# Four more raw weight buffers between head 4 and the merge, and freed memory used from its last reader on

## The chip, the cores and the metric

The kernel runs on the 8 cores of one Trainium2 chip. Each core computes 128 of the 1024 output rows (one query block) and reads all weights by itself; the cores do not talk to one another. The metric is the device time of the slowest core in microseconds (us). Engines of a core: PE (TensorE, matrix products; it loads its stationary operand in a queue of its own, PEld), DVE (VectorE), ACT (ScalarE), POOL (GpSimd), SP (SyncE, which here only issues DMAs), and 16 DMA engines.

## What is computed

One layer, all in f32:

```python
xn = rmsnorm(h, norm_mix_g); proj = xn @ w_in            # u (pool channels), q, k, v
y_a = multiscale_pool(u, w_pool_group, pool_scale) @ w_a_proj   # windows 2/4/8/16, minus the token
y_b = diff_attention(q, k, v, rel_bias, lam, ...) @ w_b_proj    # 8 heads, two softmax maps each
g_a, g_b = split(sigmoid(xn @ w_gate + b_gate))
h = h + (g_a * y_a + g_b * y_b) @ w_out
h = h + cross_attention(rmsnorm(h), rmsnorm(mem), w_cq, w_ckv, w_co)   # 4 heads, 256 memory rows
h = h + square(relu(rmsnorm(h) @ w_ff1)) @ w_ff2                 # hidden 4096
return rmsnorm(h, final_norm_g)
```

## The kernel before

Each f32 product is made of three products in the fp32r type: with a = a_hi + a_lo and b = b_hi + b_lo, PE adds a_hi b_hi, a_hi b_lo and a_lo b_hi in one PSUM bank (lines 860 to 862). So each weight and each activation is split first: a high part is a copy in fp32r (POOL for the earlier weights, line 789; ACT for the later ones, from the second ck load on, line 1246), the low part is the difference, always on DVE (line 1622).

Weights come in units of 512 KB, 170 in all, in the order in which PE uses them: keys, values and gates for the heads; then ck (keys of the cross-attention), u (the pool channels of w_in, eight units), b (w_b_proj, eight), mix (w_pool_group, two), a (w_a_proj), out, cq, cv, co, up, down. A unit goes through one raw buffer ("slot", w_raw, 4 KB in each partition), then into a pair w_hi and w_lo. SP issues the loads of all units in order (`load_units`, line 693). Before a load it waits until the slot is free: either the split of the unit that was in the slot before is done (it waits for the semaphore w_lo), or, for a slot's first use at a place that another tensor held, a named step of PE is done (tensor_done). SP does nothing else meanwhile, so a load that waits holds up all behind it; head h's bias tile, the pooled rows and the residual go through the same queue. Line 752 and what follows sets between which bias tiles units are loaded.

Which slot a unit gets is planned ahead by `_slots` (line 369). `RAW_POOLS` (line 389) lists groups of slots: first slot, how many, from which unit, to which unit (not included), and the PE step that must be done before the first use. Of the slots that exist for a unit the planner takes the one that is free earliest, counted in PE steps. `FIRST["b", 0]` is the number of the first unit of b's first half, `("attend", 7)` the step in which the last head's probabilities meet the values. The slots lie at places that other tensors use at other times: slot 4 in the own rows' transposed input, slots 10 to 13 where the values and the memory's transpose lie (64 KB), slot 18 at the bias tile.

The order of the instructions on PE, ACT, DVE and POOL is written out by hand. ACT and DVE each make parts of weights some units ahead of PE (`high_for`, `split_for`), in fixed places between their other work; an instruction that waits there for a load holds up the activations behind it. A PE step that needs an activation's columns waits for ACT's high and DVE's low part. At the end of the attention PE runs: the last head, ck, u, transposes of the heads ("heads"), transposes of u ("u cols"), b's first half, mix, b's second half, a, and then the merge of both branches. `head_square` (line 1325) sums the squares of a head's output on ACT and leaves the squares themselves in a scratch tile (`OSQ`, line 466).

Of the kernel before, what the change touches and what calls it, by code (L numbers as in the profile page):

```python
# [31 lines left out]
P = 128  # L32
S = 1024
D = 1024
KT = D // P
ST = S // P
HALF = 512
HEADS = 8
# [13 lines left out]
KB = 1024  # L52
# [12 lines left out]
C_X, C_OWN, C_MEM, C_H1, C_H2, C_H3, C_SUB = 0, 8, 10, 12, 14, 16, 19  # L65
# [5 lines left out]
FIRST = {}  # L71
# [297 lines left out]
def _slots(pools, free):  # L369
# [14 lines left out]
END = len(UNITS)  # L384
# [4 lines left out]
RAW_POOLS = [  # L389
    (0, 4, 0, END, None),  # L390
    (5, 2, 0, END, None),
    (4, 1, FIRST["k", HEADS - 1], END, ("scores", 6, 0)),
    (7, 1, FIRST["b", 1], END, ("heads", 1)),
    (8, 2, FIRST["ck", 3], END, ("merged", 1)),
    (10, 4, FIRST["b", 0], FIRST["cv", 0] + 4, ("attend", HEADS - 1)),
    (14, 4, FIRST["up", 2] + 1, END, ("cv", 1, 3)),
    (18, 1, FIRST["up", 0] + 4, END, ("cross probs", 1)),
    (19, 2, FIRST["up", 2] + 5, END, ("cross out", 1)),
# [7 lines left out]
    (8, 2, FIRST["co", 0] + 4, END, ("cross scores", 1)),  # L406
    (10, 2, FIRST["up", 0], END, ("cross out", 1)),
]
RAW_SLOTS = 21


def _split_at(u):
# [19 lines left out]
def build(nc, t, out):  # L432
    ctx = ExitStack()
    with ctx:
        origin = (nc.sbuf_base + 63) // 64 * 64

        def at(name, shape, offset, dt=F32):
            n = 4
            for s in shape[1:]:
                n *= s  # L440
            assert origin + offset + n <= nc.sbuf_top, name
            return nc.alloc_sbuf_tensor_at(name, shape, dt, offset=origin + offset)
# [20 lines left out]
        WA = at("window_a", [P, KT // 2, XW], 100 * KB)  # L463
        EDGE = at("pooled_edge", [P, KT // 2, HALO], 100 * KB + 2304)
        FIXA = at("edge_factors", [P, GROUPS, HALO], 100 * KB + 2560)
        OSQ = at("head_squared", [P, P], 103 * KB)
        WB = at("window_b", [P, KT // 2, XW], 72 * KB)
        PB = at("pooled_staged", [P, 2, KT // 2 * P], 76 * KB)

# [26 lines left out]
        offset_of = {}  # L496

        def keep(name, shape, dt=F32):
            nonlocal o
            offset_of[name] = o  # L500
            n = 4
            for s in shape[1:]:
                n *= s
            tensor = at(name, shape, o, dt)
            o += (n + 31) // 32 * 32
            return tensor
# [5 lines left out]
        XR = keep("own_t", [P, KT, XW])  # L512
        XOH = XTH[:, 1, :, HALF - P:]
        XOL = XTL[:, 1, :, HALF - P:]
        for i in range(2):
            keep(f"spare_{i}", [P, KT, P])

# [10 lines left out]
        O = keep("attn_out", [P, HEADS, P])  # L528
# [5 lines left out]
        SS = keep("sum_squares", [P, NSTAT])  # L534
# [7 lines left out]
        RL = keep("exp_recips", [P, HEADS, 2])  # L542
# [10 lines left out]
        FLIP = keep("flip", [P, P])  # L553

        for start, count in ((offset_of["own_t"], 1), (offset_of["spare_0"], 2), (offset_of["attn_out"], 1),
                             (offset_of["gates"], 2), (64 * KB, 4), (32 * KB, 4), (104 * KB, 1), (114 * KB, 2)):
            for i in range(count):
                WR.append(at(f"w_raw_{len(WR)}", [P, KT * P], start + i * slot_bytes))

# [17 lines left out]
        def sem(name):  # L577
            return ctx.enter_context(nc.semaphore(name))
# [3 lines left out]
        bank_free = [sem(f"bank_free_{b}") for b in range(8)]  # L582
        w_loaded = [sem(f"w_loaded_{i}") for i in range(RAW_SLOTS)]
        w_hi = sem("w_hi")
# [35 lines left out]
        own_t = sem("own_t")  # L620
# [225 lines left out]
        def _(pe):  # L846
# [12 lines left out]
            def product(acc, ah, al, bh, bl, start, stop):  # L859
                mm(acc, ah, bh, start=start, stop=False)  # L860
                mm(acc, ah, bl, start=False, stop=False)  # L861
                return mm(acc, al, bh, start=False, stop=stop)  # L862
# [110 lines left out]
            def gate(part):  # L973
                for j in range(2):
                    acc = fill(("gate", part // 2)) if part % 2 + j == 0 else PS[BANK["gate", part // 2][0]]
                    wh, wl = unit(FIRST["gate", part, j])
                    for i in range(2):
                        k = 4 * (part % 2) + 2 * j + i
                        ins = product(acc, XOH[:, k, :], XOL[:, k, :], wh[:, i, :], wl[:, i, :], k == 0, k == KT - 1)
                    ins.then_inc(tensor_done, 1)  # L980
# [23 lines left out]
            def sum_squares(half):  # L1004

                acc = fill(("x squares", half))
                pe.wait_ge(x_summed, 3 * (half + 1))
                for i in range(4):
                    c = half * HALF + i * P
                    ins = mm(acc[:, i:i + 1], XRSTD[:, c:c + P], ONES[:, 0:1], start=True, stop=True)  # L1010
                ins.then_inc(tensor_done, 1)

            def rstd_rows(half):

                acc = fill(("x rows", half))
                pe.wait_ge(x_diagonals, half + 1)
                mm(acc, ONES[:], XDIAG[half][:], start=True, stop=True).then_inc(tensor_done, 1)

            def q_heads(i):
                wait_taken("q", i)  # L1020
                flipped(("q heads", i), QN[:], i)
# [18 lines left out]
            sum_squares(1)  # L1040
            half("q", 0, (XOH, XOL))
            rstd_rows(1)
            v_job(0, 3)
            pe.wait_ge(flip_loaded, 16)
            q_heads(0)
            half("q", 1, (XOH, XOL))

# [180 lines left out]
        def _(act):  # L1228
# [29 lines left out]
            def square(what, src, out, column, scale=1.0):  # L1258
                if SQUARED[what] > 1:

                    act.wait_ge(squared, SQUARED[what] - 1)
                A(out, src, ACT.Square, scale=scale, accum_out=column).then_inc(squared, 1)
# [61 lines left out]

            def head_square(h):
                act.wait_ge(*in_sbuf("attend", h))
                square(("head", h), O[:, h, :], OSQ[:], SS[:, C_SUB + h:C_SUB + h + 1], scale=RL[:, h, 0:1])

            act.dma_start(COLS[:], t["columns"]).then_inc(columns_loaded, 16)

# [124 lines left out]
            h = HEADS - 1  # L1455
# [90 lines left out]
            for i in range(2):  # L1546
# [7 lines left out]
                for cl in range(2):  # L1554
                    c = 2 * i + cl
                    ins = A(NAT[1][:, c * CDH:(c + 1) * CDH], PS[bank][:, cl * CDH:(cl + 1) * CDH], ACT.Copy,
                            scale=CRL[:, c:c + 1])
# [560 lines left out]
```

## Time and profile before

| | |
|---|---|
| runs | 518.82, 519.39, 576.36 us; median 519.39 us |
| the profiled execution | 516.75 us |
| its span (first to last instruction), slowest core | 514.9 us; 509.3 to 514.9 us over the cores |
| PE busy | 486.5 us, 94% |
| DVE, ACT, POOL busy | 367.2, 284.8, 86.8 us |
| DMA | 106.87 MB, 208 GB/s over the span |

Times in rows count from the core's first instruction. A row of a timeline gives the start, the duration, the engine, the line, the operation and what it writes and reads; in brackets the time that the engine stood idle before it and what ended that. SP's rows are issues of DMAs, not the transfers; consecutive issues of one line and matrix are joined, and their duration then reaches from the first issue to the end of the last. DMA share is the mean busy share of the 16 DMA engines.

### The profile page before, as it was taken

The numbers are of one execution on the slowest core, as the hardware profiler recorded it, in microseconds if no ns is written. First come the engines' busy times: TensorE is split into PE (matmuls) and PEld (weight loads), VectorE is DVE, ScalarE is ACT, GpSimd is POOL, SyncE is SP. The second block draws the span as 40 slices with busy tenths as digits, with TensorE's granted clock in tenths as the row PEclk, the third lists the DMA queues.
The fourth block names the chain that finished last, engine by engine and source line by source line (L and its number), as shares of the span: only waits on it lengthen the run. The fifth ranks groups of instructions, "written<-read, shape, count | busy, mean of one in ns | idle before, by whom it ended". The sixth has DMA issues, their size and how long they took to land.

```text
span 514.9 us, 7271 instructions; the slowest of 8 cores (509.3 to 514.9 us)
## 1 busy us (share of the span) xinstructions
PE 486.5 (94%) x2810; PEld 423.2 (82%) x2810; DVE 367.2 (71%) x465; ACT 284.8 (55%) x424; POOL 86.8 (17%) x64
## 2 busy tenths in 40 slices
PE   0899999999999999999999997999999999999994
PEld 0688878899888998889989986888888878888883
DVE  0879996783366525671079986989876589987992
ACT  1872353331243113752255887767777479998771
POOL 0203332252141602440122100000100001000130
PEclk9999999999999999999999998999999999999998
DMA  7984607441165514484059799999999799999961
GB/s 181 330 242 108 197 4 217 114 159 64 25 200 156 173 42 89 121 226 137 1 146 324 181 311 306 304 336 301 315 299 316 223 323 313 293 339 294 319 231 41
DMA packets 65347, 106.87 MB, mean 208 GB/s; under 512 B 3321, under 2 KB 25210, under 8 KB 65058
## 3 DMA queue, kind: packets, MB, share of 16 engines
q1 hardware_dynamic: 63874, 103.98, 67.0%
q10 hardware_dynamic: 1440, 2.45, 1.3%
q8 instruction: 22, 0.36, 0.3%
q14 instruction: 11, 0.09, 0.0%
HBM read 103.75 MB, written 2.66 MB: 207 GB/s over the span
## 4 chain that ended last, share of the span: by engine, by line
PE 68%; DVE 14%; issue 5%; DMA 5%; ACT 3%; SPq 2%; POOL 1%; POOLq 0%; DVEq 0%; ACTq 0%
PE bank L860 19%; PE bank L862 19%; PE bank L861 19%; DVE w_lo L1622 8%; PE transpose_banks L885 3%; DMA w_raw<-in_w_b_proj 3%; PE bank L946 2%; DMA w_raw<-in_w_in 2%; SPq L713 2%; PE score_banks L931 1%; PE score_banks L930 1%; POOL natural L841 1%; PE score_banks L860 1%; DVE x_t_squared L1687 1%; PE score_banks L862 1%
## 5 line engine op out<-in xcount | busy, mean ns | idle before, releaser
L1622 DVE TENSOR_TENSOR w_lo<-w_raw,w_hi 128x1024 fp32r<-128x1024 f32 x170 | 206.9, 1258 | 16.6 <-POOL w_hi L789 12.9
L1246 ACT ACTIVATE w_hi<-w_raw 128x1024 fp32r<-128x1024 f32 x128 | 128.6, 1053 | 20.3 <-DMA w_raw<-in_w_ff 6.1
L860 PE MATMUL bank<-w_hi,x_t_hi 128*128 128x256 f32 (+1 forms) x288 | 86.8, 301 | 0.0
L861 PE MATMUL bank<-w_lo,x_t_hi 128*128 128x256 f32 (+1 forms) x288 | 84.9, 295 | 0.0
L862 PE MATMUL bank<-w_hi,x_t_lo 128*128 128x256 f32 (+1 forms) x288 | 84.9, 295 | 0.0
L789 POOL TENSOR_SCALAR w_hi<-w_raw 128x1024 fp32r<-128x1024 f32 x38 | 46.8, 1238 | 127.5 <-PE bank L862 97.7
L860 PE MATMUL bank<-x_t_hi,w_hi 128*128 128x512 f32 x128 | 52.0, 406 | 16.7 <-DVE x_t_lo L1679 15.4
L860 PEld LDWEIGHTS bank<-w_hi,x_t_hi 128*128 128x128 f32 x288 | 55.1, 191 | 2.4 <-issue 1.1
L861 PEld LDWEIGHTS bank<-w_lo,x_t_hi 128*128 128x128 f32 x288 | 55.1, 191 | 1.6 <-issue 0.5
L862 PEld LDWEIGHTS bank<-w_hi,x_t_lo 128*128 128x128 f32 x288 | 55.1, 191 | 1.3
L1759 DVE CUSTOM_DVE_ANT_0 scores<-score_banks,bias_tile 128x1024 f32<-128x1024 f32 x16 | 19.6, 1225 | 50.4 <-PE score_banks L931 49.9
L862 PE MATMUL bank<-x_t_hi,w_lo 128*128 128x512 f32 x128 | 50.8, 397 | 0.0
L861 PE MATMUL bank<-x_t_lo,w_hi 128*128 128x512 f32 x128 | 50.8, 397 | 0.0
L860 PE MATMUL bank<-w_hi,act_t_hi 128*128 128x512 f32 (+1 forms) x120 | 47.4, 395 | 3.4 <-DVE act_t_lo L1663 2.3
L1308 ACT ACTIVATE values<-bank,rstd 128x256 f32<-128x256 f32 x32 | 13.3, 472 | 61.4 <-PE bank L862 60.8
L862 PE MATMUL bank<-w_hi,act_t_lo 128*128 128x512 f32 (+1 forms) x120 | 46.3, 386 | 0.0
L861 PE MATMUL bank<-w_lo,act_t_hi 128*128 128x512 f32 (+1 forms) x120 | 46.1, 385 | 0.0
L860 PEld LDWEIGHTS bank<-x_t_hi,w_hi 128*128 128x128 f32 x128 | 24.7, 193 | 23.0 <-DVE w_lo L1622 15.4
L1314 ACT ACTIVATE scores<-scores,neg_max 128x1024 f32<-128x1024 f32 x16 | 18.4, 1153 | 28.5 <-DVE neg_max L1759 28.5
L833 POOL TENSOR_TENSOR rstd<-variance,lambda_parts 128x1 f32<-128x1 f32 (+1 forms) x4 | 6.0, 1491 | 163.3 <-DVE variance L1656 147.5
L1296 ACT ACTIVATE keys_hi_lo<-bank 64x512 fp32r<-64x512 f32 x16 | 9.5, 592 | 39.8 <-DVE bank L1713 39.8
L860 PEld LDWEIGHTS bank<-w_hi,act_t_hi 128*128 128x128 f32 x120 | 22.7, 189 | 9.4 <-DVE act_t_lo L1663 2.5
(217 smaller groups left out, 953.8 us busy)
## 6 DMA issues: line engine op xcount, KB each, us to landing
w_raw<-in_w_ff SPq DMA_DIRECT2D x64, 512.0 KB, 11.8
w_raw<-in_w_in SPq DMA_DIRECT2D x32, 512.0 KB, 9.6
w_raw<-in_w_gate SPq DMA_DIRECT2D x16, 512.0 KB, 10.4
w_raw<-in_w_ckv SPq DMA_DIRECT2D x16, 512.0 KB, 13.8
x_t<-in_x_keys_t SPq DMA_DIRECT2D x8, 512.0 KB, 11.8
bias_tile<-row_scratch SPq DMA_DIRECT2D x8, 512.0 KB, 6.7
w_raw<-in_w_b_proj SPq DMA_DIRECT2D x8, 512.0 KB, 13.9
w_raw<-in_w_a_proj SPq DMA_DIRECT2D x8, 512.0 KB, 13.5
```

Source lines behind the costliest of these rows:

```text
L713: sp.dma_start(XT[half][:, 2 * i:2 * i + 2, :], rows.rearrange("(k p) n -> p k n", p=P)).then_inc(x_loaded[4 * half + i], 16)
L789: nc.gpsimd.tensor_scalar(WH[slot][:], WR[RAW[u][0]][:], 1.0, 1.0, ALU.mult, ALU.mult).then_inc(w_hi, 1)
L860: mm(acc, ah, bh, start=start, stop=False)
L861: mm(acc, ah, bl, start=False, stop=False)
L862: return mm(acc, al, bh, start=False, stop=stop)
L885: ins = nc.tensor.transpose(bank[:, c:c + n], tile, IDN[0:n, 0:n])
L946: ins = mm(acc[:, 0:P], AT[:, i, :], VS[:, 2 * i + h % 2, :], start=(i == 0), stop=(i == ST - 1))
L1246: A(WH[slot][:], WR[RAW[high][0]][:], ACT.Copy).then_inc(w_hi_act, 1)
L1308: ins = A(VS[:, 2 * n:2 * n + 2, :], tiles(PS[BANK["v", pair, j][0]])[:, 2 * i:2 * i + 2, :], ACT.Copy, scale=RS[:, C_X + n:C_X + n + 1])
L1314: A(PM[:, m, :], PM[:, m, :], ACT.Exp, scale=-1.0, bias=NM[:, h % 2, m:m + 1], accum_out=LS[:, h, m:m + 1]).then_inc(exp_done, 1)
L1622: V.tensor_tensor(WL[slot][:], WR[RAW[split][0]][:], WH[slot][:].bitcast(F32), ALU.subtract).then_inc(w_lo, 1)
L1759: signal_free(V.tensor_tensor_reduce(out=PM[:, m, :], in0=SC[:, :], in1=BT[:], scale=-(DH ** -0.5), scalar=3e38, op0=ALU.add, op1=ALU.min, ...
```

## The change

The groups of slots are changed. Three slots are added and one existing place gets an earlier use:

- slot 21, at 100 KB, where the trailing sums of the pooling lay until head 4: units from the last value pair on, up to the first mix unit
- slots 22 and 23, at 80 KB, where the keys lie until the last scores: units from u's second group on, up to b
- slot 18, at the bias tile: used already from b up to the second cv half, and then again from `up` on as before

Four existing slots wait for the last reader of their place instead of a later common step: slot 4 from the last value pair on, after the second scores of head 4 (before: from the last keys on, after the first scores of head 6); slots 12 and 13, where the memory's transpose lies, from u's last group on and after the first ck step's second half (before: from b on and after the last head's attend). Slots 10 and 11 stay as they were. Since the place at 100 KB is reused, the squares of heads 4 to 7 go into a second scratch tile behind slot 4.

```diff
--- before.py
+++ after.py
@@ -389,10 +389,14 @@
 RAW_POOLS = [
     (0, 4, 0, END, None),
     (5, 2, 0, END, None),
-    (4, 1, FIRST["k", HEADS - 1], END, ("scores", 6, 0)),
+    (4, 1, FIRST["v", 3], END, ("scores", 4, 1)),
+    (21, 1, FIRST["v", 3], FIRST["mix", 0], ("scores", 4, 1)),
+    (22, 2, FIRST["u", 1], FIRST["b", 0], ("scores", HEADS - 1, 1)),
     (7, 1, FIRST["b", 1], END, ("heads", 1)),
     (8, 2, FIRST["ck", 3], END, ("merged", 1)),
-    (10, 4, FIRST["b", 0], FIRST["cv", 0] + 4, ("attend", HEADS - 1)),
+    (10, 2, FIRST["b", 0], FIRST["cv", 0] + 4, ("attend", HEADS - 1)),
+    (12, 2, FIRST["u", 3], FIRST["cv", 0] + 4, ("ck", 0, 1)),
+    (18, 1, FIRST["b", 0], FIRST["cv", 1], ("probs", HEADS - 1, 1)),
     (14, 4, FIRST["up", 2] + 1, END, ("cv", 1, 3)),
     (18, 1, FIRST["up", 0] + 4, END, ("cross probs", 1)),
     (19, 2, FIRST["up", 2] + 5, END, ("cross out", 1)),
@@ -406,7 +410,7 @@
     (8, 2, FIRST["co", 0] + 4, END, ("cross scores", 1)),
     (10, 2, FIRST["up", 0], END, ("cross out", 1)),
 ]
-RAW_SLOTS = 21
+RAW_SLOTS = 24
 
 
 def _split_at(u):
@@ -463,7 +467,7 @@
         WA = at("window_a", [P, KT // 2, XW], 100 * KB)
         EDGE = at("pooled_edge", [P, KT // 2, HALO], 100 * KB + 2304)
         FIXA = at("edge_factors", [P, GROUPS, HALO], 100 * KB + 2560)
-        OSQ = at("head_squared", [P, P], 103 * KB)
+        OSQ = [at("head_squared_0", [P, P], 103 * KB)]
         WB = at("window_b", [P, KT // 2, XW], 72 * KB)
         PB = at("pooled_staged", [P, 2, KT // 2 * P], 76 * KB)
 
@@ -512,6 +516,7 @@
         XR = keep("own_t", [P, KT, XW])
         XOH = XTH[:, 1, :, HALF - P:]
         XOL = XTL[:, 1, :, HALF - P:]
+        OSQ.append(at("head_squared_1", [P, P], offset_of["own_t"] + 4 * KT * P))
         for i in range(2):
             keep(f"spare_{i}", [P, KT, P])
 
@@ -553,7 +558,8 @@
         FLIP = keep("flip", [P, P])
 
         for start, count in ((offset_of["own_t"], 1), (offset_of["spare_0"], 2), (offset_of["attn_out"], 1),
-                             (offset_of["gates"], 2), (64 * KB, 4), (32 * KB, 4), (104 * KB, 1), (114 * KB, 2)):
+                             (offset_of["gates"], 2), (64 * KB, 4), (32 * KB, 4), (104 * KB, 1), (114 * KB, 2),
+                             (100 * KB, 1), (80 * KB, 2)):
             for i in range(count):
                 WR.append(at(f"w_raw_{len(WR)}", [P, KT * P], start + i * slot_bytes))
 
@@ -1324,7 +1330,7 @@
 
             def head_square(h):
                 act.wait_ge(*in_sbuf("attend", h))
-                square(("head", h), O[:, h, :], OSQ[:], SS[:, C_SUB + h:C_SUB + h + 1], scale=RL[:, h, 0:1])
+                square(("head", h), O[:, h, :], OSQ[h // 4][:], SS[:, C_SUB + h:C_SUB + h + 1], scale=RL[:, h, 0:1])
 
             act.dma_start(COLS[:], t["columns"]).then_inc(columns_loaded, 16)
```

No unit is loaded in another order; what a unit's load waits for changes. The first place is SP between the bias tile of head 7 and the loads of b: the pooled rows, the second ck unit's last load, the first u loads, the residual, and the other u loads. The number behind w_raw_ is the slot. Before:

```order
L764 DMA pooled_75<-pooled_scratch 128x4096 [waits pooled_stored_1,pooled_stored_0,tensor_done]
L706 DMA w_raw_4_159<-in_w_ckv 128x4x256 [waits tensor_done]
L706 DMA w_raw_1_106<-in_w_in 128x4x256 [waits w_lo]
L706 DMA w_raw_2_107<-in_w_in 128x4x256 [waits w_lo]
L706 DMA w_raw_3_108<-in_w_in 128x4x256 [waits w_lo]
L706 DMA w_raw_5_160<-in_w_in 128x4x256 [waits w_lo]
L769 DMA residual_100<-in_x_own 128x1024 [waits k_scaled]
L706 DMA w_raw_0_105<-in_w_in 128x4x256 [waits w_lo]
L706 DMA w_raw_6_161<-in_w_in 128x4x256 [waits w_lo]
L706 DMA w_raw_4_159<-in_w_in 128x4x256 [waits w_lo]
L706 DMA w_raw_1_106<-in_w_in 128x4x256 [waits w_lo]
```

With the change:

```order
L770 DMA pooled_75<-pooled_scratch 128x4096 [waits pooled_stored_1,pooled_stored_0,tensor_done]
L712 DMA w_raw_4_160<-in_w_ckv 128x4x256 [waits w_lo]
L712 DMA w_raw_6_162<-in_w_in 128x4x256 [waits w_lo]
L712 DMA w_raw_21_177<-in_w_in 128x4x256 [waits w_lo]
L712 DMA w_raw_0_106<-in_w_in 128x4x256 [waits w_lo]
L712 DMA w_raw_1_107<-in_w_in 128x4x256 [waits w_lo]
L775 DMA residual_100<-in_x_own 128x1024 [waits k_scaled]
L712 DMA w_raw_2_108<-in_w_in 128x4x256 [waits w_lo]
L712 DMA w_raw_3_109<-in_w_in 128x4x256 [waits w_lo]
L712 DMA w_raw_22_178<-in_w_in 128x4x256 [waits tensor_done]
L712 DMA w_raw_23_179<-in_w_in 128x4x256 [waits tensor_done]
```

The second u load has slot 21 instead of slot 2, and the last two wait for a PE step (the last scores, in slots 22 and 23) instead of the splits of units that were in slots 4 and 1.

The second place is SP behind it: b's first four loads, the two of mix, b's second four and a's first. Before:

```order
L706 DMA w_raw_10_165<-in_w_b_proj 128x2x512 [waits tensor_done]
L706 DMA w_raw_11_166<-in_w_b_proj 128x2x512 [waits tensor_done]
L706 DMA w_raw_12_167<-in_w_b_proj 128x2x512 [waits tensor_done]
L706 DMA w_raw_13_168<-in_w_b_proj 128x2x512 [waits tensor_done]
L706 DMA w_raw_2_107<-in_w_pool_group 128x4x256 [waits w_lo]
L706 DMA w_raw_3_108<-in_w_pool_group 128x4x256 [waits w_lo]
L706 DMA w_raw_5_160<-in_w_b_proj 128x2x512 [waits w_lo]
L706 DMA w_raw_0_105<-in_w_b_proj 128x2x512 [waits w_lo]
L706 DMA w_raw_6_161<-in_w_b_proj 128x2x512 [waits w_lo]
L706 DMA w_raw_7_162<-in_w_b_proj 128x2x512 [waits tensor_done]
L706 DMA w_raw_4_159<-in_w_a_proj 128x2x512 [waits w_lo]
```

With the change:

```order
L712 DMA w_raw_5_161<-in_w_b_proj 128x2x512 [waits w_lo]
L712 DMA w_raw_4_160<-in_w_b_proj 128x2x512 [waits w_lo]
L712 DMA w_raw_12_168<-in_w_b_proj 128x2x512 [waits tensor_done]
L712 DMA w_raw_13_169<-in_w_b_proj 128x2x512 [waits tensor_done]
L712 DMA w_raw_18_174<-in_w_pool_group 128x4x256 [waits tensor_done]
L712 DMA w_raw_6_162<-in_w_pool_group 128x4x256 [waits w_lo]
L712 DMA w_raw_10_166<-in_w_b_proj 128x2x512 [waits tensor_done]
L712 DMA w_raw_11_167<-in_w_b_proj 128x2x512 [waits tensor_done]
L712 DMA w_raw_0_106<-in_w_b_proj 128x2x512 [waits w_lo]
L712 DMA w_raw_1_107<-in_w_b_proj 128x2x512 [waits w_lo]
L712 DMA w_raw_2_108<-in_w_a_proj 128x2x512 [waits w_lo]
```

The first two loads of b wait for splits of ck units instead of the last head's attend, the next two for the first ck step; the mix loads use slots 18 and 6 and not the slots of the second and third u unit; b's second half begins in slots 10 and 11, and its last load waits for a split instead of the transposes of the heads.

## Rows read from the trace of the kernel before

**Rows 1.** The view by core: span and mean granted TensorE clock.
```profile
core 0: 509.3 us, clock 0.996
...
core 4: 514.9 us, clock 0.994
...
core 7: 514.8 us, clock 0.994
```

**Rows 2.** Busy time by stretch, core 4: columns in the first row.
```profile
core 4: us, PE busy (x) PEld busy (x) DVE busy (x) ACT busy (x) POOL busy (x), PEclk, DMA share, GB/s
...
280.00:288.00 8.00, 8.00 (x72) 8.00 (x70) 7.63 (x10) 5.81 (x9) 0.00 (x0) 1.00 0.76 244
288.00:296.00 8.00, 8.00 (x69) 8.00 (x68) 7.54 (x11) 6.56 (x10) 2.51 (x1) 1.00 0.81 182
296.00:304.00 8.00, 7.51 (x64) 7.34 (x63) 6.94 (x9) 7.39 (x9) 0.00 (x0) 1.00 0.99 310
304.00:320.00 16.00, 12.68 (x69) 10.73 (x69) 11.78 (x12) 12.13 (x15) 0.00 (x0) 0.92 1.00 311
320.00:340.00 20.00, 19.98 (x102) 16.73 (x101) 19.36 (x22) 13.35 (x15) 0.00 (x0) 0.98 0.97 315
...
380.00:400.00 20.00, 20.00 (x113) 17.36 (x112) 14.41 (x20) 15.09 (x25) 0.00 (x0) 1.00 0.90 292
```

**Rows 3.** Timeline, core 4, PE: start, us, operation; idle before, who ended it.
```profile
312.63 0.36 PE L860 MATMUL bank<-w_hi,act_t_hi 128*128 128x256 f32 x1 [1.07 <-DVE w_lo L1622]
...
316.55 0.39 PE L860 MATMUL bank<-w_hi,act_t_hi 128*128 128x256 f32 x1 [2.25 <-DVE act_t_lo L1663]
```

**Rows 4.** Timeline, core 4, ACT: making high parts of late loads.
```profile
309.08 1.06 ACT L1246 ACTIVATE w_hi<-w_raw 128x1024 fp32r<-128x1024 f32 x1 [0.82 <-DMA w_raw<-in_w_pool_group]
...
311.39 1.06 ACT L1246 ACTIVATE w_hi<-w_raw 128x1024 fp32r<-128x1024 f32 x1 [0.76 <-DMA w_raw<-in_w_b_proj]
314.23 1.06 ACT L1246 ACTIVATE w_hi<-w_raw 128x1024 fp32r<-128x1024 f32 x1 [1.78 <-DMA w_raw<-in_w_b_proj]
```

**Rows 5.** SyncE's waits, core 4, 261.5 to 300 us: total, times, longest.
```profile
SPq L706 <- DVE w_lo L1622: 25.9, 9, 6.4
```

**Rows 6.** Timeline, DVE, last head's output: cores 0, 4 and 7 in turn.
```profile
285.77 0.29 DVE L1779 TENSOR_SCALAR attn_out<-bank 128x128 f32<-128x128 f32 x1
...
288.31 0.28 DVE L1779 TENSOR_SCALAR attn_out<-bank 128x128 f32<-128x128 f32 x1
...
289.51 0.28 DVE L1779 TENSOR_SCALAR attn_out<-bank 128x128 f32<-128x128 f32 x1
```

**Rows 7.** Timeline, core 4, SyncE: issues of weight loads, joined by matrix.
```profile
262.40 13.67 SPq L706 DMA_DIRECT2D w_raw<-in_w_in  x4
...
279.33 9.46 SPq L706 DMA_DIRECT2D w_raw<-in_w_in  x4
288.83 4.24 SPq L706 DMA_DIRECT2D w_raw<-in_w_b_proj  x4
...
295.74 8.38 SPq L706 DMA_DIRECT2D w_raw<-in_w_b_proj  x4
```

**Rows 8.** Timeline, core 4, DVE: last scores read, and two splits.
```profile
276.93 1.23 DVE L1759 CUSTOM_DVE_ANT_0 scores<-score_banks,bias_tile 128x1024 f32<-128x1024 f32 x1
...
281.58 1.22 DVE L1622 TENSOR_TENSOR w_lo<-w_raw,w_hi 128x1024 fp32r<-128x1024 f32 x1
...
292.79 1.22 DVE L1622 TENSOR_TENSOR w_lo<-w_raw,w_hi 128x1024 fp32r<-128x1024 f32 x1
```

**Rows 9.** Timeline, core 4, DVE near the end.
```profile
508.16 0.76 DVE L2060 TENSOR_TENSOR residual<-bank,residual 128x256 f32<-128x256 f32 x2 [5.12 <-PE bank L862]
```

**Rows 10.** PE waits: core 0, core 6, and core 7 (280 to 345 us).
```profile
PE bank L860 <- DVE act_t_lo L1946: 0.3, 1, 0.3
...
PE bank L860 <- DVE act_t_lo L1946: 1.8, 1, 1.8
...
PE bank L860 <- DVE w_lo L1622: 2.4, 2, 2.0
```

## Prediction

> **What bounds the kernel now.** I read the page first, then the cores, then PE (TensorE) in time order through the stretch of the change, and last what each engine ahead of PE waits for there. The span of the slowest core is 514.9 us [rows 1], and the execution took 516.75 us with what lies around the span: 1.85 us more. The median of the runs shown is 519.39 us, 2.64 us above this execution. I work out a difference on the profiled spans and subtract it from the median.
>
> Core 0 is done at 509.3 us, core 7 at 514.8, core 4 at 514.9 [rows 1]. PE of core 4 is busy 8.00 of 8.00 us from 280 on and 20.00 of 20.00 later [rows 2], so it is the bound nearly throughout. Between head 7 and the merge it stands still twice: 1.07 us before 312.63 us for a weight's low part (w_lo), and 2.25 us before 316.55 us for the low part of an activation tile (act_t_lo) [rows 3]. Both come at the step that multiplies the pooled columns by the group weights (mix).
>
> The cause is two engines back. ScalarE (ACT) makes the weights' high parts and the activations' high parts in one fixed order. It stands still for DMA three times just there: 0.82 us for a pool_group load, then 0.76 and 1.78 us for w_b_proj loads, 3.36 us in all [rows 4]. Everything behind it on ACT is late by as much, the activation columns among it, and PE waits.
>
> Why do those loads land late? SyncE issues them one after another, and each waits until its buffer is free. From 261.5 to 300 us SyncE waits 25.9 us in nine waits for w_lo, that is for the split of an older unit in the same buffer [rows 5]. So the DMA engines run short: their share is 0.76 and 0.81 from 280 to 296 us, at 244 and 182 GB/s, and 0.97 to 1.00 at 310 to 315 GB/s from 296 to 340 us [rows 2]. The shortage is over before the loads that are late land; it put the whole stream back, and a full stream cannot catch up.
>
> **How much this costs, seen between cores.** The copy of the last head's output (attn_out) is a good mark, since no PE wait for a late load lies ahead of it in this stretch. It starts at 285.77 us on core 0, 288.31 on core 4, 289.51 on core 7 [rows 6]. To the end of the span it is 223.5 us on core 0, 226.6 on core 4, 225.3 on core 7 [rows 1, 6]. The work is the same, so cores 4 and 7 lose 3.1 and 1.8 us against core 0 behind the mark. On core 4 that is made up of the two waits, 1.07 and 2.25 us [rows 3], and of the granted clock: 0.92 over 16 us and 0.98 over the next 20 us [rows 2], so (0.08 x 16) + (0.02 x 20) = 1.7 us, after PE had idled in these waits. That makes 5.0 us. The 1.9 us by which it exceeds 3.1 must be what core 0 loses elsewhere and core 4, late already, does not; I give it to every core.
>
> **The change part by part.** No arithmetic is added or removed, PE, ACT, DVE and GpSimd keep their rows in their order, and SyncE issues the same loads in the same order. What changes is which buffer each load goes into, so what it waits for.
>
> The two loads for the gate of head 6 get the first new places (trailing sums). They and the six behind them are out before SyncE stops at the bias tile of head 7, and SyncE reaches the first w_in load behind it at 262.40 us [rows 7]. I cost these at nothing: the stop covers them, and without it the loads behind would only be earlier.
>
> Behind that stop, the first four u loads now take 13.67 us to issue from 262.40 [rows 7], as the second to the fourth wait for a split each. In the new order the second goes into the freed buffer at 100 KB, so it is out at about 263 us, and each of the four behind it waits for the split that now releases the load ahead of it: they move up by one place, some 3 us. The last two u loads need only the last scores step, which ended before DVE read it at 276.93 us [rows 8]; now they are the end of the row of four that runs from 279.33 to 288.79 us [rows 7], then they go out by about 280 us: 6 to 8 us earlier. The eight loads of w_b_proj and the two of pool_group are now issued from 288.83 to 304.12 us [rows 7]. Of these the first will wait for the split of 281.58 us and the last for that of 292.79 us, each 1.22 us long [rows 8]: from 282.8 to 294.0 us, 6 to 9 us earlier, if SyncE isn't held up by a full queue.
>
> What that brings is bounded by what DMA left unused. By its share: 0.24 x 8 + 0.19 x 8 = 3.4 us of full work. By bytes, at the 311 GB/s of the stretch behind: ((311 - 244) + (311 - 182)) x 8 us = 1.57 MB, 5.0 us. So the stream is 3.4 to 5.0 us earlier at 296 us. I take 3.4: a share under one is room in any case, while bytes also depend on which transfers they are. The loads that ACT waits for lose 3.36 us [rows 4], so even the lower value just covers them.
>
> The Trainium skill has a rule against this change: in HBM Reference, Specifications (TRN2), two cores share one memory domain, and with both streaming each gets about 358 GB/s. The trace agrees in so far as this core never exceeds 315 GB/s from 296 to 340 us [rows 2]. An estimate by that page's figure is a room of 358 x 16 us less the 3.4 MB moved, 2.3 MB, where the rows give 1.57 MB. If the neighbour takes the room, nothing moves: that is the first rival below.
>
> Further on, one more buffer stays in use until the cv loads; then it stands idle, and the loads from the third of the second cv half to the last but two of co wait for a split three or four units later than now: at 1.22 us a split [rows 8] up to 5 us. They are used from about 395 us on, and from 380 to 400 us PE is busy 20.00 of 20.00 us at a DMA share of 0.90 [rows 2], so loads there wait for buffers and PE for none. I cost this at nothing; without that cover it would be up to the 5 us. The second scratch tile for the head's squares changes an address only.
>
> At the end DVE has split the last unit and then idles 5.12 us until PE's last product lets it add, at 508.16 us [rows 9]. PE may come a good part of that earlier before the last loads bound it, even if their stream stayed; its start hangs on buffers that PE's progress frees, so it moves too.
>
> **The sum.** Core 0's tail holds 0.3 us of waiting for the cross-attention's activations, also behind a late load [rows 10]; without it the tail is 223.2 us. Given to each core: core 4 ends at 288.3 + 223.2 = 511.5, core 7 at 289.5 + 223.2 = 512.7. Of the cores shown core 7 is then the slowest, and 514.9 - 512.7 = 2.2 us are won. So 514.55 us for an execution like this one, and 519.39 - 2.2 = **517.2 us** for the median. Core 4's larger gain is not seen, since the slowest core sets the time.
>
> **Rivals.**
> *No change, 519.4 us.* The memory, not the buffers, sets the rate from 280 to 296 us. For it: 182 GB/s at a share of 0.81 is poorer than 311 at 1.00. Against it: SyncE's 25.9 us of waits for splits, and a share under one.
> *The stall moves and grows: slower.* Cores that lose nothing at mix lose at the fifth cq load: core 6 waits 1.8 us there for act_t_lo [rows 10], which with the clock's price from above is 3.5 us. If late cores come early and this load does not, core 7 ends at 512.7 + 1.8 + 1.7 = 516.2, 1.3 us above now: 520.7 us. It decides if less than 1.8 us of the stream's lead is left at 358 us. Against it: the stream is full from 296 to 340 us, so the lead should last.
> *More is won.* Loads in hand also end the short w_lo waits that core 0 keeps. Then core 7 gets back its two waits, 2.4 us [rows 10], and 1.7 of clock: 4.1 us. It ends at 510.7, and the median is 515.2 us.
>
> **How the numbers follow.** Forecast 0.55 (516 to 518.6 us), no change 0.17, moved stall 0.13, more 0.15. The range is 514.0 to 520.2 us: it takes in the larger gain and no change, and leaves out part of the moved stall. Two per cent, about what a measurement can tell here from no change, is 10.4 us; all PE waits behind 300 us are far less, so each of the four cases lies within it: faster 0.02, same 0.96, slower 0.02 for what I have not seen.
>
> **What would show it.** Right: the second u load issued near 263 us; DMA share above 0.95 from 280 to 296 us; no ACT wait for DMA from 305 to 318 us; PE clock 1.00 from 304 to 340 us; 223 us from the mark to the end on every core. Wrong: share filled but landings no earlier (memory bound), or a cq wait of over a microsecond on the late cores (moved stall), or a late core whose end does not follow its mark.

## The result, and the profile after

The kernel with the change takes 516.49 us (median of 9 runs, 515.58 to 518.53), the kernel before 521.18 us beside it. The ratio is 0.9931, 95% interval [0.9906, 0.9957], so 0.0069 x 519.39 = 3.6 us less, between 2.2 and 4.9. Two of the nine runs before, at 575.50 and 576.36 us, fell in a slower state and are not in the ratio. Forecast were 2.2 us less and a time of 517.2 us. Two further measurements of the same change gave 0.9954 [0.9941, 0.9966] and 0.9958 [0.9938, 0.9977], 2.4 and 2.2 us.

The profiled execution ends at 514.1 us on its slowest core, 0.8 us less than the 514.9 before [rows 1]. Other cores are the late ones here, and the latest mark is at 290.69 us where it was at 289.51 [rows 6], so executions are compared core by core, from the mark (the copy of the last head's output) to the end. Nothing shows that the change moves the mark itself: its mean over the eight cores is 287.8 and 287.7 us in two profiles of the kernel before, 288.1, 287.3 and 287.6 in three of the change. Four cores of the view by core, and the mark on the same four (0, 4, 5, 7):

```profile
core 0: 513.7 us, clock 0.998
...
core 4: 512.5 us, clock 0.996
core 5: 514.1 us, clock 0.997
...
core 7: 512.0 us, clock 0.997
```

```profile
290.69 0.28 DVE L1785 TENSOR_SCALAR attn_out<-bank 128x128 f32<-128x128 f32 x1
...
287.90 0.28 DVE L1785 TENSOR_SCALAR attn_out<-bank 128x128 f32<-128x128 f32 x1
...
290.04 0.28 DVE L1785 TENSOR_SCALAR attn_out<-bank 128x128 f32<-128x128 f32 x1
...
289.03 0.28 DVE L1785 TENSOR_SCALAR attn_out<-bank 128x128 f32<-128x128 f32 x1
```

From the mark to the end that is 223.0 us on core 0 and on core 7, 224.6 on core 4, 224.1 on core 5, against 223.5 to 226.6 before [rows 1, 6]. The other four cores have 223.0 too. Six of eight thus agree within 0.1 us, where before the eight were spread over 3.4 us.

What PE still waits for behind 280 us, on cores 0, 4, 5 and 7 in turn (total, times, longest):

```profile
PE bank L866 <- DVE w_lo L1628: 0.6, 2, 0.4
...
PE bank L866 <- DVE w_lo L1628: 1.4, 3, 0.8
...
PE bank L866 <- DVE w_lo L1628: 1.0, 3, 0.5
...
PE bank L866 <- DVE w_lo L1628: 0.6, 2, 0.4
```

The other four cores show the row of core 0. No wait for an activation tile is left; those for act_t_lo at mix [rows 3] and at the fifth cq load [rows 10] are gone. The 0.6 us that all cores share were there before too, on cores that waited for no load: splits that DVE makes late in its order. What cores 4 and 5 wait beyond that comes at the end, for loads of w_ff2 (below).

Busy time by stretch on core 4, in the columns of [rows 2]:

```profile
280.00:288.00 8.00, 8.00 (x71) 8.00 (x70) 7.70 (x9) 5.40 (x8) 0.00 (x0) 1.00 1.02 298
288.00:296.00 8.00, 8.00 (x70) 8.00 (x69) 7.53 (x11) 6.96 (x10) 2.51 (x1) 1.00 0.98 306
296.00:304.00 8.00, 7.58 (x65) 7.40 (x64) 7.07 (x9) 7.59 (x9) 0.00 (x0) 1.00 0.98 289
304.00:320.00 16.00, 15.80 (x89) 13.21 (x89) 14.93 (x16) 13.82 (x18) 0.00 (x0) 1.00 1.01 324
320.00:340.00 20.00, 19.72 (x113) 16.42 (x112) 17.87 (x20) 12.25 (x15) 0.00 (x0) 1.00 0.98 291
```

The gap from 280 to 296 us is filled: 1.02 and 0.98 at 298 and 306 GB/s, where it was 0.76 and 0.81 at 244 and 182. It is filled on every core: from 280 to 288 us the eight had shares of 0.62 to 0.82 before, and in both stretches of the three profiles of the change they have 0.93 to 1.06. From 304 to 320 us PE is busy 15.80 us (was 12.68), and its granted clock stays at 1.00 (was 0.92). SyncE's issues and its waits for splits on core 4, against [rows 7] and [rows 5]:

```profile
262.54 4.27 SPq L712 DMA_DIRECT2D w_raw<-in_w_in  x1
...
275.29 5.94 SPq L712 DMA_DIRECT2D w_raw<-in_w_in  x4
282.42 4.96 SPq L712 DMA_DIRECT2D w_raw<-in_w_b_proj  x4
287.42 2.04 SPq L712 DMA_DIRECT2D w_raw<-in_w_pool_group  x2
289.51 6.28 SPq L712 DMA_DIRECT2D w_raw<-in_w_b_proj  x4
```

```profile
SPq L712 <- DVE w_lo L1628: 17.0, 9, 3.2
```

The issue of the second u load starts at 262.54 us (and lasts 4.27 us), the last four end at 281.23 (were 288.79), the first of b goes at 282.42 (was 288.83), and b's second half is issued from 289.51 to 295.79 (was 295.74 to 304.12). SyncE waits 17.0 us for splits instead of 25.9. And ACT, in the stretch of [rows 4]:

```profile
308.96 2.00 ACT L1252 ACTIVATE w_hi<-w_raw 128x1024 fp32r<-128x1024 f32 x2
...
311.34 1.06 ACT L1252 ACTIVATE w_hi<-w_raw 128x1024 fp32r<-128x1024 f32 x1
312.77 0.60 ACT L1297 ACTIVATE natural<-bank 128x512 f32<-128x512 f32 x1 [0.38 <-PE bank L868]
313.26 1.05 ACT L1252 ACTIVATE w_hi<-w_raw 128x1024 fp32r<-128x1024 f32 x1
```

In this stretch, from 305 to 318 us, it waits for no load any more, on none of the eight cores; what it waits for once is PE. Further on it still does, as before, here for a load of w_out:

```profile
331.85 1.06 ACT L1252 ACTIVATE w_hi<-w_raw 128x1024 fp32r<-128x1024 f32 x1 [4.41 <-DMA w_raw<-in_w_out]
```

On every core of the three profiles of the change ACT's longest wait there is 1.4 to 4.8 us. PE waits for none of these loads.

### The profile page after: what moved, and what is told of

It reads as the page before. It is cut to its first block, busy times and chain, and to the rows that moved or that the text cites. A ratio compares the mean times of both kernels' runs of the same rounds, so it can differ in the third digit from the quotient of the medians.

```text
span 514.1 us, 7271 instructions; the slowest of 8 cores (508.1 to 514.1 us)
## 1 busy us (share of the span) xinstructions
PE 486.9 (95%) x2810; PEld 421.9 (82%) x2810; DVE 368.5 (72%) x465; ACT 284.6 (55%) x424; POOL 81.8 (16%) x64
## 4 chain that ended last, share of the span: by engine, by line
PE 67%; DVE 12%; issue 7%; DMA 6%; ACT 5%; SPq 2%; POOL 0%; POOLq 0%; ACTq 0%; DVEq 0%
PE bank L866 19%; PE bank L868 19%; PE bank L867 19%; DVE w_lo L1628 6%; DMA w_raw<-in_w_ff 3%; PE transpose_banks L891 3%; DMA w_raw<-in_w_in 2%; PE bank L952 2%; SPq L719 2%; PE score_banks L936 1%; PE score_banks L937 1%; ACT w_hi L1252 1%; PE score_banks L866 1%; DVE x_t_squared L1693 1%; ACT x_t_squared L1283 1%
## 5 line engine op out<-in xcount | busy, mean ns | idle before, releaser
L1320 ACT ACTIVATE scores<-scores,neg_max 128x1024 f32<-128x1024 f32 x16 | 18.4, 1153 | 28.2 <-DVE neg_max L1765 28.2
L868 PEld LDWEIGHTS bank<-x_t_hi,w_lo 128*128 128x128 f32 x128 | 24.8, 193 | 5.4
```

What stands on the lines that cost most here:

```text
L1320: A(PM[:, m, :], PM[:, m, :], ACT.Exp, scale=-1.0, bias=NM[:, h % 2, m:m + 1], accum_out=LS[:, h, m:m + 1]).then_inc(exp_done, 1)
```

## Experiments

The theory: DMA was short of loads from 280 to 296 us because SyncE stood at waits for buffers; the stream of loads was late from there on, and ACT, then PE, waited for it. The rivals: memory and not the buffers sets the rate; or what counts is not how far the stream leads but when the loads of mix themselves are issued.

For each run I give the ratio, and two numbers from its profile: when the third load of b's second half has landed, counted from the mark of its core (mean over the eight cores), and on how many cores mark to end is over 223.3 us. Single cores lie up to 3.5 us from that mean, one 5.3: with the change they have 17.3 to 23.0 us, before 20.8 to 27.2.

| kernel | ratio, 95% interval | third load of b's second half, us behind the mark | cores over 223.3 us; longest |
|---|---|---|---|
| before, two profiles | 1 | 23.7, 23.8 | 8 and 5 of 8; 226.9 |
| the change, three profiles | 0.9931, 0.9954, 0.9958 (above) | 20.1, 19.8, 19.8 | 2, 0 and 0; 224.6 |
| keys' place alone | 0.9950 [0.9938, 0.9963] | 20.7 | 1; 225.7 |
| trailing sums and slot 4 alone, twice | 0.9989 [0.9976, 1.0002], 0.9982 [0.9963, 1.0001] | 21.5, 21.5 | 2 and 4; 224.7 |
| places for b and mix alone, twice | 0.9981 [0.9968, 0.9994], 0.9993 [0.9975, 1.0011] | 21.9, 21.8 | 1 and 3; 226.8 |
| before, less of u loaded | 1.0028 [1.0010, 1.0047] | 23.8 | 8; 226.7 |
| before, less of the last u unit and of mix loaded | 0.9952 [0.9934, 0.9971] | 18.5 | 1; 223.33 |
| the change, less of w_ff1 loaded | 0.9953 [0.9936, 0.9970] | 19.4 | 0; 223.0 |

**The parts.** The whole change once more, and its parts each alone in the kernel before.

> The whole change again, to stand beside its parts. My theory: the DMA engines lacked loads from 280 to 296 us because SyncE waited for buffers; with all places the stream leads by some 5 us and every wait for loads between head 7 and the cross-attention is gone. Expected ratio 0.991 to 0.996 (3.6 us were won in the first runs), about 223.0 us from the last attn_out copy to the end on cores that wait for nothing at the end. Rival (most of the first difference is chance between executions): ratio above 0.997.

Only the keys' place:

```diff
     (4, 1, FIRST["k", HEADS - 1], END, ("scores", 6, 0)),
+    (22, 2, FIRST["u", 1], FIRST["b", 0], ("scores", HEADS - 1, 1)),
```

> The kernel before with only the two buffers at the keys' place. By the issue times of core 4 before, the last u load then goes out at 282.9 us (was 288.4) and the first mix load at 289.7 (was 293.1). My theory (what counts is how much the idle DMA engines get earlier): about 2.5 us of lead at 296 us, the largest of the three parts but short of the 3.36 us that ACT waits; ratio about 0.996, short waits left at mix on the late cores, DMA share from 280 to 288 us near 0.95. Rival (what counts is when the loads of mix and b's second half are issued): less than the b-side part gives, 0.998.

Only the trailing sums' place and the earlier slot 4 (with the second scratch tile for squares):

```diff
-    (4, 1, FIRST["k", HEADS - 1], END, ("scores", 6, 0)),
+    (4, 1, FIRST["v", 3], END, ("scores", 4, 1)),
+    (21, 1, FIRST["v", 3], FIRST["mix", 0], ("scores", 4, 1)),
```

> The kernel before with only the trailing sums' place and the earlier use of slot 4. The second u load goes out at 262.3 us (was 270.1), each of the next loads one place earlier, the first mix load at 290.1 (was 293.1). My theory: about 1.5 us of lead, ratio about 0.998, a stall at mix of 1 to 2 us left on the late cores. Rival (issue of the mix loads decides): about 0.996.

Only the places for b, mix and b's second half:

```diff
-    (10, 4, FIRST["b", 0], FIRST["cv", 0] + 4, ("attend", HEADS - 1)),
+    (10, 2, FIRST["b", 0], FIRST["cv", 0] + 4, ("attend", HEADS - 1)),
+    (12, 2, FIRST["u", 3], FIRST["cv", 0] + 4, ("ck", 0, 1)),
+    (18, 1, FIRST["b", 0], FIRST["cv", 1], ("probs", HEADS - 1, 1)),
```

> The kernel before with only the places that b, mix and b's second half gain (bias tile for b, two places of the memory's transpose from u's last group on). The mix loads go out at 289.3 and 289.8 us (were 293.1 and 294.6), nothing before 286 us goes earlier. My theory: the DMA engines are as idle as before until 286 us, so some 0.6 us of lead only; ratio 0.998 to 1.0 and the waits at mix remain. Rival (issue of the mix loads decides): 0.993 to 0.995, nearly the whole gain.

The keys' place gave 2.6 us by its ratio, as much as the whole change; the two other parts 0.6 and 1.0 us in these runs. The order keys, then the rest, is that of the theory; the rival that counts only the issue of the mix loads put the places for b and mix first, and that falls. DMA is filled by the keys' place (core 7, first fence; 0.92 to 1.06 over the eight cores) and is not by the places for b and mix (core 1, second fence; 0.62 to 0.81 over the eight cores from 280 to 288 us):

```profile
280.00:288.00 8.00, 8.00 (x70) 8.00 (x70) 7.63 (x11) 6.64 (x11) 0.00 (x0) 1.00 0.98 302
288.00:296.00 8.00, 8.00 (x69) 8.00 (x69) 7.53 (x12) 6.01 (x9) 2.51 (x1) 1.00 0.99 273
```

```profile
280.00:288.00 8.00, 8.00 (x71) 8.00 (x70) 7.62 (x11) 6.36 (x9) 0.00 (x0) 1.00 0.65 210
288.00:296.00 8.00, 8.00 (x70) 8.00 (x69) 7.53 (x11) 6.02 (x9) 2.51 (x1) 1.00 0.85 215
```

The leads were off in size. Against 23.75 us before, the third load of b's second half is 3.1 us earlier with the keys' place (expected 2.5), 2.3 with the sums' (1.5), 1.9 with the places for b and mix (0.6), and 3.7 to 4.0 with all. So they do not add up: 3.1 + 2.3 + 1.9 = 7.3. I had expected parts that sum to the whole, 4.6 us; they overlap instead. With the keys' place one core still waits at mix, 1.85 us. It is core 4, and on it the load landed 25.9 us behind the mark, on the other seven 18.6 to 21.2: there the lead had not come about, for a reason that no run shows.

The landing tells the waits at mix over all kernels. On the 104 cores of the thirteen profiles PE waits half a microsecond or more at mix on ten, and these are the ten on which the third load of b's second half landed last, 24.6 us or more behind the mark. The next four, from 24.0 us on, wait 0.2 to 0.3 us there.

In the first profiles of the two smaller parts no core waits a microsecond in one place, though their medians won little. A second profile of each was to show where. (The lead of 2.6 us that the first expectation names is 2.3 us as the mean over eight cores.)

> The trailing sums' place and slot 4 alone, for another profile: its first profile was of one of the fastest executions and shows one core with a wait of 0.5 us for the queries' activations, though the median is only 0.1% under before. My theory: in a usual execution some late cores still wait 0.5 to 2 us at mix or at the queries, as the lead is 2.6 us and the waits of before were up to 3.4. Rival (the lead is enough and the lost gain lies elsewhere): no such wait, and the cores that end last take longer than 223 us for another reason.

> The places for b, mix and b's second half alone, for another profile, for the same reason: lead 1.9 us in the first. My theory: waits of 0.5 to 2 us at mix or at the queries on some cores. Rival: none, and time lost elsewhere.

Two waits in these, for the trailing sums on core 1 and for the places for b and mix on core 6, and behind them what ACT of that core 6 waited for just before:

```profile
361.37 0.50 PE L863 MATMUL bank<-w_hi,act_t_hi 128*128 128x512 f32 x1 [1.39 <-DVE act_t_lo L1949]
```

```profile
325.73 0.80 PE L863 MATMUL bank<-w_hi,act_t_hi 128*128 128x512 f32 x1 [2.92 <-DVE act_t_lo L1949]
```

```profile
323.38 1.06 ACT L1249 ACTIVATE w_hi<-w_raw 128x1024 fp32r<-128x1024 f32 x1 [3.48 <-DMA w_raw<-in_w_a_proj]
```

With a lead of two microseconds mix is safe and the next load that ACT needs in its order is not: the wait moves to w_a_proj, to w_out or to the cross-attention's queries. That is the mechanism of the second rival ahead of the result, at a lead too small. At w_out it is seen in a PE wait of 1.04 us on core 4 with the trailing sums' place, behind one of 1.30 us that ACT has for a w_out load. Core 6 with its 226.8 us set the end of that execution at 516.4 us. The theory's expectation held, with the place of the wait further on than I had named first.

**Bytes instead of buffers.** If lateness of the stream is the cause, loading less must do what more buffers do, without any new buffer, but only where SyncE is not waiting. Two kernels leave the same 1.18 MB out of the kernel before, by loading only the first of four row tiles of three units (so part of u, or of u and mix, is missing in the result):

```diff
-                    sp.dma_start(unit_view(WR[slot], u),
-                                 src.rearrange("(k p) n -> p k n", p=P)).then_inc(w_loaded[slot], 16)
+                    raw, src = unit_view(WR[slot], u), src.rearrange("(k p) n -> p k n", p=P)
+                    if u in (FIRST["u", 0], FIRST["u", 0] + 1, FIRST["u", 1]):
+                        raw, src = raw[:, 0:1], src[:, 0:1]
+                    sp.dma_start(raw, src).then_inc(w_loaded[slot], 16)
```

> The kernel before; of the first three u units only the first row tile is loaded (128 KB of 512), so 1.18 MB less are moved ahead of SyncE's waits for splits (this leaves part of u wrong). My theory: SyncE waits for splits that come when DVE reaches them, so the loads behind go out when they did, the DMA engines are only idler from 264 to 288 us, and the waits at mix and at the cross-attention's queries stay: ratio 0.998 to 1.002. Rival (memory or the number of bytes ahead of mix sets the landing): the gain of less_late, 0.995.

The other has `u in (FIRST["u", 3] + 1, FIRST["mix", 0], FIRST["mix", 0] + 1)`.

> The kernel before; the same 1.18 MB are left out of three units that SyncE issues when its waits are over: the last u unit and both mix units (this leaves part of u and mix wrong). My theory: the loads behind them come 1.18 MB / 311 GB/s = 3.8 us earlier, about what the idle DMA engines lost, so the result is that of the change without any new buffer: ratio 0.994 to 0.997, no wait for a load at mix on any core. Rival (the buffers count by themselves, not the lead of the stream): 0.999 to 1.001.

The same bytes, taken away ahead of the waits, bring nothing (1.0028); taken away behind them, they bring 0.9952, the whole gain of the change. Core 0 of the first kernel: DMA has even less to do, and the waits at SyncE and PE stay:

```profile
280.00:288.00 8.00, 8.00 (x71) 8.00 (x70) 7.63 (x11) 6.66 (x11) 0.00 (x0) 1.00 0.59 188
288.00:296.00 8.00, 8.00 (x70) 8.00 (x69) 7.54 (x11) 6.04 (x10) 2.51 (x1) 1.00 0.72 170
```

```profile
SPq L709 <- DVE w_lo L1624: 27.5, 10, 6.7
...
PE bank L862 <- DVE act_t_lo L1948: 1.3, 2, 0.9
```

Core 2 of the second: DMA has the same gap and SyncE nearly the same waits as in the kernel before, but PE waits for no late load:

```profile
280.00:288.00 8.00, 8.00 (x70) 8.00 (x70) 7.63 (x12) 6.62 (x11) 0.00 (x0) 1.00 0.67 214
288.00:296.00 8.00, 8.00 (x69) 8.00 (x69) 7.53 (x12) 6.02 (x9) 2.51 (x1) 1.00 0.79 160
```

```profile
SPq L709 <- DVE w_lo L1624: 23.6, 9, 7.1
...
PE bank L862 <- DVE w_lo L1624: 0.6, 2, 0.4
```

So neither the buffers nor the gap as such cost time; what costs is that the loads behind the gap land late. Two of the three shortened units are the mix loads themselves, so ACT's wait for those is shortened directly; the loads of b behind them are whole, and land 5.2 us earlier. Memory as the bound falls too, since fewer bytes ahead of the waits would then have helped. One size missed: these 5.2 us, where 1.18 MB at 311 GB/s had given 3.8. The 1.0028 of the first lies just above what was expected; the kernel before, measured once more as a kernel of its own, gave 1.0015 [0.9999, 1.0031], so I read no loss from it.

> The kernel before, for a profile beside these: the late core of each pair waits at mix and the early ones at the fifth load of the cross-attention's query weights, DMA share under 0.85 between 280 and 296 us, 223.5 to 227 us from the last attn_out copy to the end; ratio 1.00.

That profile has the mix waits on late cores and a share of 0.66 and 0.72 on core 4 in the gap, as expected. But the cores are not parted as I had it: core 0 began late and waits at mix and at the queries, and three cores (1, 2 and 7) have 223.0 us without any late load. How much is lost thus differs between executions.

**The waits at the end.** Core 4 of the changed kernel's first profile, PE, and one of ACT's waits there:

```profile
497.03 0.50 PE L866 MATMUL bank<-w_hi,ff_t_hi 128*128 128x512 f32 x1 [0.84 <-DVE w_lo L1628]
```

```profile
494.66 1.06 ACT L1252 ACTIVATE w_hi<-w_raw 128x1024 fp32r<-128x1024 f32 x1 [1.46 <-DMA w_raw<-in_w_ff]
```

To see whether the last loads now bound the kernel, 0.79 MB of w_ff1 were left out of the changed kernel (`u in (FIRST["up", 4], FIRST["up", 4] + 1, FIRST["up", 4] + 2)`, half of each):

> The changed kernel; of the first three units of w_ff1's fifth group only the first of two row tiles' share is loaded (256 KB of 512 less each, 0.79 MB in all, which leaves part of the result wrong). In one profile of the changed kernel two cores waited 0.5 to 1.5 us for w_ff2 loads at about 497 us. My theory: those come late because the DMA engines are full from 400 us on and PE is early now; with 0.79 MB less no core waits there, all cores take 223.0 us from the last attn_out copy to the end; ratio 0.994 to 0.996, at most 0.5 us better than all_parts. Rival (the last loads bound all cores): more than 1 us better than all_parts, 0.993 or less.

> The whole change, another profile: no wait for a load between head 7 and the cross-attention on any core. If the waits for w_ff2 at the end, seen on two cores of the first profile and on none of the second, are a matter of the DMA's rate in an execution, some core may show them again; if they belong to one chip's memory, none does here unless it is that chip.

Less of w_ff1 gave 0.9953, the whole change in two other rounds, each against the kernel before beside it, 0.9954 and 0.9958: the last loads do not bound it as a rule. The waits of the first profile came on two cores of 24 in three profiles of the change. Why on those, is open: the runs do not tell the memory of that chip from an execution's chance.

## Why the prediction held, and where it did not

**The bound and the chain behind it** (SyncE at buffers, DMA idle, ACT late, PE late): shown by the two kernels that load less, and by the parts.

**The issue times** fell within 0.7 us: the second u load at about 263 us (262.54), the last two by about 280 (279.33 and 280.26), the first of b at 282.8 (282.42), the last of b's second half at 294.0 (294.20).

**The lead of 3.4 to 5.0 us.** The third load of b's second half lands 3.7 to 4.0 us earlier as a mean over the cores, near the lower end that was taken, and that covers ACT's 3.36 us [rows 4]. A single core can be far off: on core 4, from whose rows the lead was reckoned, it went from 27.2 to 18.4 us behind the mark between these two executions. The room was there: (298 - 244 + 306 - 182) x 8 us = 1.42 MB came in, of the 1.57 MB reckoned. The neighbour did not take it: core 5 moved 336 and 256 GB/s in the same two stretches of its own time, and core 4 at a share of about 1.0 moved 289 to 324 GB/s from 280 to 340 us. The Trainium skill, HBM Reference, Specifications (TRN2), gives each of two cores on a memory domain about 358 GB/s when both stream. These stretches of core 4 stay below that; one of another profile went over it, core 7 with the trailing sums' place alone, while core 6 moved 203 GB/s from 288 to 296 us of its own time:

```profile
288.00:296.00 8.00, 8.00 (x70) 8.00 (x69) 7.65 (x11) 6.85 (x9) 0.63 (x1) 1.00 1.05 368
```

**The tail of 223.2 us on every core.** It is 223.0 on six cores. On core 4 and core 5 a step failed: "PE may come a good part of that earlier before the last loads bound it". I took the 5.12 us that DVE idles at the end [rows 9] as room; on core 4 this is now 2.00 us, and PE met late loads before it was used up, which cost 224.6 - 223.0 = 1.6 us.

```profile
505.69 0.76 DVE L2066 TENSOR_TENSOR residual<-bank,residual 128x256 f32<-128x256 f32 x2 [2.00 <-PE bank L868]
```

The time shows little of it: without its wait core 5 would end at 290.0 + 223.0 = 513.0 us, and core 0 sets the end at 513.7 then, 0.4 us less than 514.1.

**The size of the gain.** 2.2 us rested on one execution, whose 516.75 us were less than any of the runs beside it. Since the loss at mix and at the queries differs between executions, one profile sizes it poorly: by the three measurements it is 3.6, 2.4 and 2.2 us, with 2.2 at the lower end of the first interval and inside the others. What the forecast sized too small for the first is probably the loss in the kernel before; none of its executions at 519 to 523 us has a profile, so this is not shown. That the later two come so near to 2.2 is in part luck: the sum hung on which core has the latest mark, and the two profiled spans differ by 0.8 us only. The first interval holds the 4.1 us of the rival that more is won as well; the later two end at 3.1 and 3.2 us.

**The account of core 4** (5.0 us lost in waits and clock, 3.1 us longer than core 0) left 1.9 us that I gave to losses of core 0. This step failed. Core 0 loses only 223.5 - 222.9 = 0.6 us against core 2 in the second profile of the kernel before, which waits for no late load. The rest shows when PE of core 4 is set beside PE of that core, product by product. Core 4 (first line) at the first transpose behind its stretch at a lower clock, and core 2 at the product of [rows 3] that core 4 waited 2.25 us for, and at the same transpose:

```profile
321.01 0.27 PE L885 MATMUL transpose_banks<-columns,natural 128*128 128x128 f32 x1
...
309.79 0.39 PE L860 MATMUL bank<-w_hi,act_t_hi 128*128 128x256 f32 x1
...
313.07 0.49 PE L885 MATMUL transpose_banks<-columns,natural 128*128 128x128 f32 x3
```

Counted from the marks (288.31 and 284.97 us), core 4 is 28.24 - 24.82 = 3.4 us behind after its two waits and 32.70 - 28.10 = 4.6 us at the transpose: the clock cost 1.2 us, where the granted shares had given 1.7. Then three of w_a_proj's steps, which wait a little for DVE's splits on core 2, are 0.9 us shorter on core 4, since a late PE finds these splits done. So the 1.9 us are 0.5 of clock that was counted too high, 0.9 that came back, and 0.6 of core 0, as near as these sums go. The rival that more is won counted two waits and the clock in full, 4.1 us; core 7 loses 225.3 - 222.9 = 2.4.

**The moved stall** did not come with the whole change, but it did with its parts: the lead that the full set gives keeps it away. **No change** is excluded by every interval of the whole change.

**What was costed at nothing**, the idle slot ahead of the cross-attention and the loads that wait for a later split there, cost nothing: PE is busy 20.00 of 20.00 us on core 4 from 380 to 400 us:

```profile
380.00:400.00 20.00, 20.00 (x113) 17.35 (x112) 13.49 (x21) 12.64 (x23) 0.00 (x0) 1.00 0.92 277
```

## What to carry to other kernels

Where one queue issues all loads in order, look for the stretch in which DMA idles while that queue waits for a buffer: the stall may come tens of microseconds behind it (here some 20 us at mix and 65 at the queries), on another engine, for a load that was itself issued without a wait. Test it by loading less, once ahead of the waits and once behind them: only the second helps if buffers are the cause. And count a lead against everything that comes after it, as one that is just enough for the first late load moves the wait to the next; of four new buffers, the two that were freed just ahead of the gap gave as much as all, within the measured intervals.

## What had not been expected

Once PE waits for no late load, the cores differ by what lies ahead of the mark. In each of the five profiles of the change, of the keys' place and of less w_ff1, the later core of each pair (0 and 1, 2 and 3, ...) ends 1.6 to 5.6 us behind the other, and but for the waits named above the difference is there already at the mark; with the whole change a core's time is mark + 223.0 us within 0.2 us on 22 of 24 cores. Part of it is there at the start: in the first profile PE starts at 15.93 us on core 0 and at 12.78 us on core 1, waiting for the low part of the rows:

```profile
15.93 0.76 PE L866 MATMUL bank<-x_t_hi,w_hi 128*128 128x512 f32 x1 [15.93 <-DVE x_t_lo L1685]
```

```profile
12.78 0.76 PE L866 MATMUL bank<-x_t_hi,w_hi 128*128 128x512 f32 x1 [12.78 <-DVE x_t_lo L1685]
```

The start is not all of it: from PE's first product to the mark it is 274.8 us on core 0 and 274.0 on core 1, but 277.1 on core 4 of the same profile, which starts at 10.81 us. In these profiles the time is thus the latest mark plus a constant, but for waits behind it, and further buffers between head 4 and the merge would find hardly a late load left that PE waits for (with the whole change none, with the keys' place one core's). What makes one core start later, and what it loses on the way to the mark, was not tried.

The half clock did not follow every wait of one size. Core 6 of the kernel before, behind a wait of 1.83 us at the queries, and core 4 with the keys' place alone, behind one of 1.85 us at mix (in the columns of [rows 2]):

```profile
360.00:368.00 8.00, 7.78 (x27) 6.23 (x28) 7.97 (x12) 5.59 (x7) 1.46 (x1) 0.79 1.01 306
```

```profile
312.00:320.00 8.00, 6.03 (x40) 5.18 (x39) 6.22 (x8) 6.69 (x9) 0.00 (x0) 1.00 0.97 296
```

The first was granted 0.79 over 8 us, a stretch at 1.2 GHz within the 2.4 that the second kept throughout; that is (1 - 0.79) x 8 = 1.7 us by the clock, on top of the wait. From mark to end these cores have 226.9 and 225.7 us, 3.9 and 2.7 more than the 223.0 of a core that waits for no late load. The price of a wait of nearly two microseconds is thus nearer to the wait alone on one and to twice that on the other, and the prediction, which added the clock's part each time, gave the upper of the two.
